# Seven block products in place of eight for six x jobs of the matrix-memory layer

### Which function is being tuned?

```python
def mlstm_layer(h, w_up, conv_w, conv_b, w_q, w_k, w_v, w_gates, b_gates, norm_g, skip, w_down):
    B_, S_, _ = h.shape                              # 1, 256, 1024
    xm, z = jnp.split(h @ w_up, 2, axis=-1)          # 2048 columns each
    xc = jax.nn.silu(causal_dwconv(xm, conv_w, conv_b))   # 4 taps
    q = headwise(xc, w_q)
    k = headwise(xc, w_k)
    v = headwise(xm, w_v)
    gates = jnp.concatenate([q, k, v], axis=-1) @ w_gates + b_gates
...
```

### What was edited?

x jobs 2 to 7 become seven-product jobs. TensorE does the first three quarter products of a job, then the last four of the job before, then a mixed pair; pairs come one job later than before, and the last two stand behind half-jobs of z. VectorE makes the forms of h and of job 2 right after the second half of the norm, ahead of the modulation columns (`ada_finish`) and the rescaling of x, and the forms of job i + 2 ahead of the convolution of job i; ScalarE's copies follow. The forms lie in three places that are free until the layer's later part. Some numbers of the token forms' semaphore move by one group.

```diff
@@ -593,6 +593,10 @@
         ml_values_at = ml_keys_at + IT * T
         ml_forms = [token_forms(ml_values_at + i * 4 * quarter_n, KD) for i in range(2)]
         ml_slots = [in_row(at + i * FORMS * quarter_n) for at in (ml_keys_at, 0) for i in range(2)]
+        ml_x_slots = [form_place(t1_flat[:, 0:quarter_n], t1_flat, quarter_n),
+                      form_place(stats[:, 0:quarter_n], stats, quarter_n),
+                      form_place(ml_k[:, IT - 2:IT, :].rearrange("p k t -> p (k t)"),
+                                 ml_q[:, IT - 4:IT, :].rearrange("p k t -> p (k t)"), 0)]
         ml_ct = small[:, 64:64 + NT * ML_HEADS].rearrange("p (j h) -> p j h", h=ML_HEADS)
 
         sbk = Place(0)
@@ -680,6 +684,7 @@
             groups = [(fast_up(stack, l), first_slots if stack == 1 else last_slots, names),
                       (fast_down(stack, l), cond_slots if stack == 1 else last_slots, names)]
             if (stack, l) == (2, 1):
+                groups.append((plan["ml_x"][2:], ml_x_slots, alone))
                 groups.append((plan["ml_out"][1:3], ml_slots, alone))
             if (stack, l) == (2, 2):
                 groups.append((sb_jobs()[3:], sb_slots, beside_rows))
@@ -709,7 +714,7 @@
                 eng.wait_ge(s.unit_used, before + 1)
 
         def tform_no(stack, l, u=None):
-            mixers = (0, 0, 2, 3)[l] if stack == 2 else 0
+            mixers = (0, 0, 3, 4)[l] if stack == 2 else 0
             return 3 * (4 * fast_stages.index((stack, l)) + (0 if u is None else u + 1) + mixers)
 
         def sb_tform_no():
@@ -718,7 +723,11 @@
 
         def ml_tform_no(u):
 
-            return 3 * (4 * fast_stages.index((2, FAST_FROM)) + u)
+            return 3 * (4 * fast_stages.index((2, FAST_FROM)) + 1 + u)
+
+        def ml_x_tform_no():
+
+            return 3 * 4 * fast_stages.index((2, FAST_FROM))
 
         def corners(unit, kt):
 
@@ -1875,7 +1884,7 @@
 
             def mixed_pairs(n):
 
-                for p in {3: (0,), 4: (1, 2), 5: (3,), 6: (4, 5), 7: (6,)}[n]:
+                for p in {3: (0,), 4: (1,), 5: (2,), 6: (3, 4), 7: (5,)}.get(n, ()):
                     mixed_pair(p)
 
             def pick_gates():
@@ -1937,10 +1946,20 @@
                     mm = pe.matmul(M[3][:, r:r + T], ones[:, :], red[:, r:r + T], start=True, stop=True)
                 mm.then_inc(s.hstat_ready, 1)
 
-            heads(ml_x_jobs, "mean", glu_jobs(2, 1)[2], 1, mixed_pairs)
-            run(ml_z_jobs[0], h_tile)
+            heads(ml_x_jobs[:2], "mean", glu_jobs(2, 1)[2], 1)
+            over_x = (h[:, :, :], hform, ml_x_tform_no())
+            for n in range(2, IT // 2):
+                first_products(ml_x_jobs[n], 0, *over_x)
+                if n > 2:
+                    last_products(ml_x_jobs[n - 1], 0, *over_x)
+                mixed_pairs(n)
+            beside = itertools.chain(*(parts(job, h_tile) for job in ml_z_jobs))
+            fill(beside, KD)
+            last_products(ml_x_jobs[-1], 0, *over_x)
+            fill(beside, KD)
+            mixed_pair(IT // 2 - 2)
+            fill(beside, KD)
             mixed_pair(IT // 2 - 1)
-            beside = itertools.chain(*(parts(job, h_tile) for job in ml_z_jobs[1:]))
             fill(beside, 4)
             pick_gates()
             fill(beside, 20)
@@ -2562,20 +2581,26 @@
                     act.activation(dst, pair(M[i]), ACT.Copy).then_inc(s.mq_read, 1)
 
             for i, job in enumerate(plan["ml_x"]):
-                out_of(job, ml_x[:, 2 * i:2 * i + 2, ML_TAPS - 1:])
-                if i:
-                    ml_gate(2 * i - 2)
-                    ml_gate(2 * i - 1)
-                for p in {3: (0,), 4: (1, 2), 5: (3,), 6: (4, 5), 7: (6,)}.get(i, ()):
+                if i < 2:
+                    out_of(job, ml_x[:, 2 * i:2 * i + 2, ML_TAPS - 1:])
+                    continue
+                if i > 2:
+                    keep_corner(plan["ml_x"][i - 1])
+                ml_gate(2 * i - 4)
+                ml_gate(2 * i - 3)
+                keep_mid(job)
+                for p in {3: (0,), 4: (1,), 5: (2,), 6: (3, 4), 7: (5,)}.get(i, ()):
                     keep_pair(p)
-            ml_gate(IT - 2)
-            ml_gate(IT - 1)
+            keep_corner(plan["ml_x"][-1])
+            for m in range(IT - 4, IT):
+                ml_gate(m)
 
             def keep_z(i):
 
                 out_of(plan["ml_z"][i], ml_z[:, 2 * i:2 * i + 2, :], ACT.Silu)
 
             keep_z(0)
+            keep_pair(IT // 2 - 2)
             keep_pair(IT // 2 - 1)
             act.wait_ge(s.gt_ready, 1)
             act.activation(red[:, 0:T], M[3][:, 0:T], ACT.Copy).then_inc(s.gt_read, 1)
@@ -3198,7 +3223,7 @@
                         weight_forms(unit, kt)
                 return more_forms
 
-            def glu(stack, l):
+            def glu(stack, l, after_norm=lambda: None):
 
                 gates, values, downs = glu_jobs(stack, l)
                 more_forms = form_maker(stack, l)
@@ -3297,6 +3322,7 @@
                     due(s.xc_ready, 2 * KD)
                 else:
                     post_norm(downs, 1, 2 * l + 1)
+                    after_norm()
                 ada_finish(l if stack == 1 else l + 2)
                 if stack == 2:
                     rescale_x(2 * l + 1)
@@ -3784,13 +3810,30 @@
                                              in1=hgs[:, k, :], op0=ALU.mult, op1=ALU.mult).then_inc(s.h_ready, 1)
             due(s.h_ready, KD)
             branch_out("hg_out", 2, 2)
-            glu(2, 1)
+            x_todo = iter(plan["ml_x"][2:])
+
+            def x_forms(count):
+
+                for _, made in itertools.islice(x_todo, count):
+                    weight_forms(made[0][0], made[0][2])
+
+            def first_x_forms():
+
+                vec.wait_ge(s.h_ready, due(s.h_ready, 0) + 2 * KD)
+                row_forms(h[:, :, :], hform)
+                x_forms(1)
+
+            glu(2, 1, first_x_forms)
 
 
             vec.wait_ge(s.bd_ready, 2)
             vec.memset(ml_x[:, :, 0:ML_TAPS - 1], 0.0).then_inc(s.mpads_ready, 1)
             own(s.mpads_ready, 1)
             for i, job in enumerate(plan["ml_x"]):
+                if 0 < i < IT // 2 - 1:
+                    x_forms(1)
+                if i >= 2:
+                    join_tiles(job, ml_x[:, 2 * i:2 * i + 2, ML_TAPS - 1:])
                 read_out(vec, job)
                 convolve([(ml_xc[:, m, :], [ml_x[:, m, j:j + T] for j in range(ML_TAPS)],
                            [pcol("ml_conv_w_2", j * IT + m) for j in range(ML_TAPS)], pcol("ml_conv_b_2", m))
```

### What does the profiler show before the change?

One profiled execution on the slowest core, in us unless ns is written; L12 is line 12 of the kernel. 1 busy time (PEld: TensorE's weight loads), 2 busy tenths in 40 slices (PEclk: granted clock), 3 DMA queues, 4 the chain that ended last, 5 costly groups with the idle time before them and its releaser, 6 DMA issues.

```text
span 2403.9 us, 42597 instructions
## 1 busy us (share of the span) xinstructions
PE 2379.8 (99%) x17844; PEld 2186.9 (91%) x17844; DVE 1636.7 (68%) x3084; ACT 729.3 (30%) x1473; POOL 151.8 (6%) x268
## 2 busy tenths in 40 slices
PE   9999999999999999999999999999999999999998
PEld 7878999987899998999998899998899999889998
DVE  6653887566289947698744499954477984638983
ACT  3441220144321121533132243223423431544321
POOL 2000010000022000010000021021000000000000
PEclk9999999999999999999999999999999999999999
DMA  7935887574398756498654398754334555335542
GB/s 218 243 88 175 302 293 251 147 188 119 106 310 286 271 180 187 159 314 297 201 174 135 107 324 286 254 186 121 116 114 157 174 168 167 107 110 171 163 163 97
DMA packets 403273, 458.43 MB, mean 191 GB/s; under 512 B 50751, under 2 KB 374776, under 8 KB 403084
## 3 DMA queue, kind: packets, MB, share of 16 engines
q1 hardware_dynamic: 370098, 340.53, 45.4%
q0 software_dynamic: 29936, 112.73, 13.0%
q10 hardware_dynamic: 3050, 2.46, 0.4%
HBM read 451.48 MB, written 1.29 MB: 188 GB/s over the span
## 4 chain that ended last, share of the span: by engine, by line
PE 95%; DVE 2%; issue 1%; DMA 1%; ACT 0%; ACTq 0%; DVEq 0%; SPq 0%
PE job_bank L1034 34%; PE job_bank L1110 33%; PE job_bank L1089 11%; PE mix_bank L1089 4%; PE job_bank L1616 4%; PE mix_bank L1535 1%; PE job_bank L1118 1%; PE mix_bank L1563 1%; PE job_bank L1591 1%; PE mix_bank L1577 1%; PE mix_bank L1065 1%; PE mix_bank L1907 0%; PE job_bank L1340 0%; PE mix_bank L2011 0%; DMA sb_ring<-in_ffn_w_down 0%
## 5 line engine op out<-in xcount | busy, mean ns | idle before, releaser
L1034 PE MATMUL job_bank<-sb_h,sb_ring 128*128 128x256 f32 (+1 forms) x2880 | 645.8, 381 | 0.3 <-DVE sb_h L3375 0.3
L1034 PEld LDWEIGHTS job_bank<-sb_h,sb_ring 128*128 128x128 f32 (+1 forms) x2880 | 535.8, 189 | 83.3 <-issue 11.4
L3066 DVE SCALAR_TENSOR_TENSOR sb_arena<-sb_arena,sb_c_act 128x1024 f32<-128x1024 f32 x168 | 215.3, 1282 | 4.2
L3180 DVE SCALAR_TENSOR_TENSOR sb_arena<-sb_arena,sb_par 128x256 f32<-128x256 f32 x440 | 204.4, 505 | 8.8 <-ACT sb_arena L2189 4.9
L1110 PE MATMUL job_bank<-sb_t,sb_ring 128*128 128x128 f32 x1536 | 203.6, 275 | 1.2 <-DVE sb_ring L3116 1.2
L1110 PE MATMUL job_bank<-sb_h,sb_ring 128*128 128x128 f32 x1440 | 190.5, 275 | 0.0
L1110 PEld LDWEIGHTS job_bank<-sb_t,sb_ring 128*128 128x128 f32 x1536 | 187.3, 192 | 1.4 <-DVE sb_ring L3116 1.4
L1089 PE MATMUL job_bank<-sb_h,sb_ring 128*128 128x128 f32 x1600 | 184.1, 275 | 1.4 <-ACT sb_h L2502 1.4
L1110 PEld LDWEIGHTS job_bank<-sb_h,sb_ring 128*128 128x128 f32 x1440 | 179.2, 192 | 4.3 <-issue 1.6
L1089 PEld LDWEIGHTS job_bank<-sb_h,sb_ring 128*128 128x128 f32 x1600 | 181.2, 192 | 1.8 <-issue 1.6
L1110 PE MATMUL job_bank<-sb_t,sb_arena 128*128 128x128 f32 x1320 | 174.9, 275 | 0.8 <-DVE sb_arena L3121 0.8
(11 more groups left out here) (530 smaller groups left out, 3346.9 us busy)
## 6 DMA issues: line engine op xcount, KB each, us to landing
sb_arena<-in_ada_w POOLq DMA_DIRECT2D x96, 1024.0 KB, 7.1
sb_ring<-in_ffn_w_up SPq DMA_DIRECT2D x88, 1024.0 KB, 5.2
sb_ring<-in_w_up SPq DMA_DIRECT2D x44, 1024.0 KB, 7.1
sb_ring<-in_ffn_w_down SPq DMA_DIRECT2D x32, 1024.0 KB, 5.4
sb_ring<-in_w_in SPq DMA_DIRECT2D x24, 1024.0 KB, 6.6
sb_ring<-in_w_down SPq DMA_DIRECT2D x16, 1024.0 KB, 5.6
sb_ring<-in_hg_w_in SPq DMA_DIRECT2D x16, 1024.0 KB, 5.5
sb_ring<-in_ml_w_up SPq DMA_DIRECT2D x16, 1024.0 KB, 5.6
```

Source lines behind the costliest of these rows:

```text
L1034: mm = pe.matmul(o, st, mv, start=(k0 + k == 0 and t == 0), stop=(k0 + k == kn - 1), skip_group_check=True)
L3066: ins = vec.scalar_tensor_tensor(out=o, in0=w, scalar=col, in1=o, op0=ALU.mult, op1=ALU.add)
L3180: ins = vec.scalar_tensor_tensor(out=o, in0=fraw[:, i % 2, v, j:j + T], scalar=pcol(column, (l * FFN_TAPS + j) * width + c), in1=o, op0=AL ...
```

### What were the times without the change?

| | |
|---|---|
| time, median of 3 runs | 2404.84 us (2402.72 to 2406.2) |
| the profiled execution | 2405.74 us, span 2403.9 us |
| TensorE matmul busy | 2379.8 us, 99% |
| VectorE busy | 1636.7 us, 68% |
| ScalarE busy | 729.3 us, 30% |
| granted TensorE clock, mean | 0.998 |
| 1632 to 1702 us (x jobs and mixed pairs): TensorE, VectorE, ScalarE busy | 69.59, 22.19, 25.23 us of 70 |
| DMA share in that stretch | 0.36 |

### Did it help?

Run time stayed within half a per cent, up by 0.33%.

| | before | after |
|---|---|---|
| time, median of 6 runs each | 2403.66 us (2401.4 to 2406.2) | 2411.41 us (2410.69 to 2412.92) |
| ratio | | 1.0033, 95% interval 1.002 to 1.0045 |
| the profiled execution | 2405.74 us, span 2403.9 us | 2411.43 us, span 2409.7 us |
| TensorE, VectorE, ScalarE busy | 2379.8, 1636.7, 729.3 us | 2377.3, 1660.4, 729.9 us |
| first x job after the halves, to the first matmul of the down projection | 148.22 us | 155.87 us |

The account below looks back on a forecast made before the run. TensorE, busy nearly all of the span, was taken to set the end. 8.0 us lost, 4.0 given back and some 1.5 for handovers made about 5.5 us slower: 2410.3 us, range 2405 to 2415.5 us.

Parts of the forecast that it names:

- The gain: Six x jobs by seven block products on TensorE, 6.24 us each against 6.9 us direct: about 4.0 us given back.
- The wait: Start of the new x jobs: TensorE stands 6.6 us until VectorE has the second such job's first weight form.
- second wait: Soon after, in the second seven-product job: TensorE waits another 1.0 us for its last weight form.
- longer operations beside GpSimd: At the start, VectorE's operations look longer while GpSimd is busy; with both pauses of TensorE, 8 us taken as lost.
- handovers through the one buffer of partial sums: In the new x jobs: passing on partial sums through a single buffer was to cost some 1.5 us.
- the granted clock: TensorE's clock after the pause: no row showed the effect; it could only add time, and no size was given.
- The way to the other side: Second job's forms ready before TensorE needs them: 4 us kept, 2401 us; VectorE's order speaks against it; chance of faster 0.05.

### Why was the prediction right?

**The main cause.** The kernel got 7.75 us slower because VectorE's chain at the start of the stage (16.0 us) is longer than the work that TensorE has to lay over it (8.3 us), and TensorE stands for 7.66 us (1627.3 to 1634.9 us). The chain runs from h to the first convolution: differences of h, weight forms (sums of weight blocks) of the first seven-product job, modulation columns, rescaling of x, convolution, and only then the forms of the second such job. With the first two of the six jobs run directly again, so that TensorE has 13.8 us of work that needs no form, the pause was gone, and the time from the first x job behind those by halves to the down projection was 145.8 us, against 155.9 with the whole change and 148.2 before. With the rescaling of x (3.3 us) moved out of the chain the pause shrank to 4.62 us and the kernel took 2408.64 us, against 2411.41 us.

**The gain was sized rightly.** The prediction took 6.9 us for a direct job and 6.24 us for one by seven quarter products, 4.0 us in all for six. In the steady part a job with its mixed pair repeats every 8.91 us, 9.57 us before. An eighth of the products is saved, but the smaller matmuls (0.89 us for four of 128x128, two records each) are dearer for their size than 16 of 128x256: about 10% of a job's time is saved and not 12.5%.

**The wait was found, and its sum sized rightly.** It was worked out as 6.6 us from VectorE's durations, and taken as 8 us together with a second wait of 1.0 us and longer operations beside GpSimd. Measured, the first wait alone was 7.66 us, and the second did not show. The chain was 1.3 us longer than worked out, since VectorE's operations were indeed longer: forms of h 3.2 us for 2.7, weight forms 2.95 for 2.6, the convolution 4.1 for 3.9.

**Two smaller terms were wrong, against each other.** The 1.5 us forecast for handovers through the one buffer of partial sums did not come: from the first mixed pair to the last, TensorE was idle 0.2 us at most between jobs. In their place came what the prediction left without a price, the granted clock. It fell to 0.50 in the pause, three quarter products took 5.57 us for 2.68, and 2.9 us were lost. The second wait, forecast as 1.0 us, lay under this: the slow quarter ended just as the last weight form came. With TensorE kept busy through the pause by matmuls without use, the clock stayed at 1.00, that wait showed with 0.83 us, and 1.77 us were won up to the first mixed pair (the first matmuls for q, k and v). The Trainium skill's page "TensorE: Matmul & The Clock Gate", in Part 1 ("What's actually happening"), says that the array's clock is gated to half by how busy the engine has been of late; by that rule, the trace agrees, with 0.50 after the pause and 1.00 with the filler.

**The sum.** Forecast +5.5 us (2410.3 us), measured +7.75 us (2411.41 us) by the medians and +7.65 us from the first x job behind those by halves to the down projection. There, from start to start, the wait cost 7.8, the clock 2.9 and a later wait at the first head 0.9; less the gain of 4.0 that makes 7.6. The last wait was not forecast: the trace shows VectorE waiting there for a copy of the gate values that landed later than before, and why it did is open. It was there with 0.80 and 0.83 us in two of the variants and not in the one with TensorE kept busy, so it may differ from one execution to the next. That the forecast time lay within 1.1 us of the measured one is in part luck: a term of 1.5 us that did not come stood in for 2.9 and 0.9 us that did, and the median of the kernel before came out 1.2 us lower with six runs than with the three that the forecast started from. By the difference, the forecast was 2.25 us short.

**The way to the other side**, the forms of the second job in time, was ruled out by the program's order on VectorE. It would not have been enough either: with these forms made ahead of the rescaling and the first convolution, TensorE stood 8.47 us at the next place, for ScalarE's copy of the partial sums, and the kernel took 2412.65 us. The prediction did not see this second place; moving both, with the rescaling later, was not tried.

### What carries over to other kernels?

A change that saves work on the engine that sets the end by giving work to another can be paid first at the start of its stage, where the other engine has its own chain and nothing has run ahead; price that chain from the last common input to the second item, not only the steady rate. One late operation can hide a second one behind the same chain, so look for everything that the waiting engine will need from there before moving one. Let the first items run in the old way while the forms for the later ones are made: here four jobs of eight made the time from there to the down projection 2.5 us shorter (too little to be told by the time of the whole kernel, 2401.94 us against 2403.3), and six made it 7.65 us longer.

### What did the runs show of the hardware?

These pauses of TensorE cost more than their length: after 7.66 and 8.47 us without a matmul, and after 4.62 us too, the granted clock was at the lower level (0.50 of 2.4 GHz) for the first quarter products; behind the first of them, three of these took 2.9 us more than at the upper level. With 7.9 us of multiplying by the identity in place of the pause it stayed at 1.00.

While GpSimd built the block-diagonal weights (busy 8.00 of 8 us from 1624 to 1632 us), VectorE's operations on 128x512 took 0.77 to 0.88 us, and 0.68 to 0.69 us after it had ended; six convolution operations took 3.19 us for 2.71. The change comes with GpSimd's end from run to run: the first form of the second job took 0.68 us in the changed kernel, behind GpSimd's end at 1634.0 us, and 0.88 us with the rescaling moved, where GpSimd worked until 1635.6 us and the form came at 1630.47 us. The Trainium skill's page "SBUF — State Buffer", section "SBUF: two separate sides", says that VectorE and GpSimd share a pair of ports by an exclusive lock; the longer operations fit that, but no run here took GpSimd's work away to show it.
